# Moving the split of the block's last operand, GpSimd's sums and three steps of the mixer in a hybrid layer kernel

### What is the reference?

```python
h_in = rms_norm(x, pre_mix_norm_w)
proj = h_in @ w_in                          # q, k, v, output gate o, two gates, convolution value and gate
h_tilde = mlstm_chunkwise(q, k, v, i_pre, f_pre)        # 4 heads x 128, 16 chunks of 128 tokens
h_norm = (h_tilde - mean) * rsqrt(var + EPS)            # over each head: the head norm
y_mlstm = sigmoid(o_pre) * h_norm * mlstm_norm_w
y_conv = silu(layer_norm(causal_depthwise_conv(u)))     # u = value * sigmoid(gate), width 31
x = x + rms_norm(concat(y_mlstm, y_conv) @ w_out, post_mix_norm_w)
h2 = rms_norm(x, pre_mlp_norm_w)
a = relu(h2 @ w_ff1)                                    # 1024 -> 4096
x = x + rms_norm((a * a) @ w_ff2, post_mlp_norm_w)      # 4096 -> 1024
```

### What does the change do?

- At the change of blocks, ACT and DVE split the token operand of a slot (`high_x`, `low_x`) ahead of the slot's weights and, in slot 3, ahead of ACT's square and DVE's `combine`, instead of behind them. POOL's `combine_w1(17)` waits for the split of P5 instead of P4.
- POOL's last `combine_h2` moves from the end of phase b (behind `combine_w1(1)`) to behind `combine_w1(3)`, and its store on SP's queue from g = 0 to g = 2. The four operations of `combine_w1(0)` stand in rounds 10, 12, 14 and 16 instead of 10 to 13.
- In the second chunk ACT's `yc_high(1)` (with its wait for `th_out`) goes behind `denominators(1)` and `head_roots(1)`, DVE's `yc_low(1)` behind `normalise_heads(1)`, and the wait for `th_out` stands in `normalise_heads` ahead of the writing of y.
- In the last chunk (c = 15) PE makes `transpose_h2(12)` ahead of `transpose_y(15)`, and DVE's `low_x("P1")` goes behind `post_scale(14, 0)` and `post_scale(14, 1)`. In round 17 nothing but the place in the text changes for `prefetch["start"]`.

```diff
--- before.py
+++ after.py
@@ -1370,10 +1370,11 @@
                     scale_q(pool, c)
                 if c == NCH + 3:
                     prefetch["combine"](pool, 1)
-                if c >= 5 and c % 2 == 1:
+                elif c >= 5 and c % 2 == 1:
                     combine_h2(pool, (c - 5) // 2)
-                if NCH // 2 + 2 <= c < NCH // 2 + 6:
-                    prefetch["combine"](pool, 0, [c - NCH // 2 - 2])
+                if c % 2 == 0 and NCH // 2 + 2 <= c <= NCH:
+                    prefetch["combine"](pool, 0, [(c - NCH // 2 - 2) // 2])
+            late["last_sums"] = lambda pool: combine_h2(pool, NPAIR - 1)
 
         def tensor_parts(pe):
             def scores(c):
@@ -1469,11 +1470,13 @@
                         pe.wait_ge(sem["evac"][e], evacs(N_SLOTS - 1, e))
                 if c + 1 < NCH:
                     scores(c + 1)
+                if c == NCH + 1:
+                    prefetch["start"](pe, OPS[:1])
+                if c == NCH - 1:
+                    transpose_h2(c - 3)
                 if c < NCH:
                     transpose_y(c)
-                if c == NCH + 1:
-                    prefetch["start"](pe, OPS[:1])
-                if 3 <= c < NCH + 2:
+                if 3 <= c < NCH + 2 and c != NCH - 1:
                     transpose_h2(c - 3)
                 if 1 <= c <= NCH:
                     project(c - 1, 1)
@@ -1559,13 +1562,14 @@
 
         def scalar(act):
             do = scalar_parts(act)
-            for k in range(2):
-                act.wait_ge(sem["th_out"][k], 16 * th_stores(N_SLOTS - 1, k))
-            do["yc_high"](1)
             for c in range(1, NCH + 3):
                 if c < NCH:
                     do["denominators"](c)
                     do["head_roots"](c)
+                if c == 1:
+                    for k in range(2):
+                        act.wait_ge(sem["th_out"][k], 16 * th_stores(N_SLOTS - 1, k))
+                    do["yc_high"](1)
                 if c + 1 < NCH:
                     weights(act, c + 1)
                 if c + 1 < NCH:
@@ -1640,6 +1644,9 @@
                 link(nc.vector.tensor_tensor(s_h, rs_h, rden, ALU.mult))
                 if c >= 1:
                     dve.wait_ge(sem["y_t"], c)
+                if c == 1:
+                    for k in range(2):
+                        dve.wait_ge(sem["th_out"][k], 16 * th_stores(N_SLOTS - 1, k))
                 for h in range(H):
                     i = nc.vector.tensor_scalar(y_of(c)[:, h * P:(h + 1) * P], head_ps(2, h)[:, 0:HD],
                                                 aggr[:, 2 * h:2 * h + 1], s_h[:, h:h + 1], ALU.subtract, ALU.mult)
@@ -1707,11 +1714,12 @@
         def vector(dve):
             do = vector_parts(dve)
             prefetch["eps"](dve)
-            do["yc_low"](1)
             for c in range(1, NCH + 3):
                 if c < NCH:
                     do["update_state"](c)
                     do["normalise_heads"](c)
+                if c == 1:
+                    do["yc_low"](1)
                 if c + 1 < NCH:
                     exponents(dve, c + 1)
                 if c == NCH + 1:
@@ -1725,8 +1733,6 @@
                     do["weigh"](c + 1)
                 if c < NCH:
                     do["y_low"](c)
-                if c == NCH - 1:
-                    prefetch["low_x"](dve, "P1")
                 if c == NCH + 1:
                     prefetch["low_x"](dve, "P6")
                     do["sum_squares"](NCH - 1)
@@ -1737,6 +1743,8 @@
                 if 1 <= c <= NCH:
                     do["post_scale"](c - 1, 0)
                     do["post_scale"](c - 1, 1)
+                if c == NCH - 1:
+                    prefetch["low_x"](dve, "P1")
                 if c + 1 < NCH:
                     do["yc_low"](c + 1)
             late["evacuate"] = lambda: do["evacuate_h2"](NCH - 1)
@@ -1875,7 +1883,7 @@
 
         pool.wait_ge(sem["w1_in"], 16 * (g + 1))
         if g == NFP + 1:
-            pool.wait_ge(sem["xs_lo"], x_count("P4", 1, 1))
+            pool.wait_ge(sem["xs_lo"], x_count("P5", 1, 1))
         for i in parts:
             op, a, b = T_1[i]
             if g >= 1:
@@ -2104,7 +2112,7 @@
                 load_x(sp, "P3", 1)
             if g + 2 < NGRP:
                 load_w1(sp, g + 2)
-            if g == 0:
+            if g == 2:
                 late["store_sums"](NPAIR - 1)
             if g == NFP - 1:
                 load_x(sp, OPS[3], 1)
@@ -2157,6 +2165,8 @@
     def gpsimd(pool):
         for g in range(2, NGRP):
             combine_w1(pool, g)
+            if g == 3:
+                late["last_sums"](pool)
         for op in OPS_2[1:]:
             add_grains(pool, op)
         for i in range(0, 2 * NPAIR, 2):
@@ -2219,6 +2229,8 @@
                 nc.scalar.activation(c_1[:], ps1("P1", g), ACT.Copy).then_inc(sem["copy"], 1)
                 if g >= 1:
                     late_squares(g - 1)
+            if (g, s) in x_later:
+                high_x(act, x_later[(g, s)], 1)
             if g + 1 < NGRP:
                 high_w1(act, OPS[s - 1], g + 1)
             if s == 3:
@@ -2233,8 +2245,6 @@
                 relu_square(c_11, "11", "C11", g, quad("P1", g))
             if s == 7:
                 relu_square(c_21, "21", "C21", g, c_21[:])
-            if (g, s) in x_later:
-                high_x(act, x_later[(g, s)], 1)
 
         def late_squares(g):
             relu_square(c_7, "22", "C22", g, quad("P4", g))
@@ -2345,12 +2355,12 @@
                 gather("C22", c_7, c_7, "P5", g)
                 gather("V", c_x, c_x, "P5", g)
                 gather("C12", c_x, c_x, "P3", g)
+            if (g, s) in x_later:
+                low_x(dve, x_later[(g, s)], 1)
             if g + 1 < NGRP:
                 low_w1(dve, OPS[s - 1], g + 1)
             if s == 3 and g >= 1:
                 combine(g - 1)
-            if (g, s) in x_later:
-                low_x(dve, x_later[(g, s)], 1)
 
         def read(n):
```

### What did one profiled run look like?

The page is one execution under the profiler, slowest core; times in us unless marked ns, Lnnn a source line. Parts: engine busy times, 40 slices in busy tenths (PEclk is TensorE's granted clock), DMA queues, the critical chain, the costliest instruction groups (busy, mean ns, idle before and its releaser), DMA issues. The chain is left out here.

```text
span 2102.3 us, 26900 instructions
## 1 busy us (share of the span) xinstructions
PE 2071.3 (99%) x10031; PEld 1736.4 (83%) x10031; DVE 1441.7 (69%) x1993; ACT 914.2 (43%) x1557; POOL 412.9 (20%) x252
## 2 busy tenths in 40 slices
PE   9999999999999999899999899999999999999998
PEld 8897878879788888688888788888788888888887
DVE  6897999889467777876666866666654535624285
ACT  6632434343444445644555644554331313313163
POOL 0000000000002322332332322332263034400012
PEclk9999999999999999999999999999999999999999
DMA  5121212113556975855446655445766455443376
GB/s 202 31 86 52 63 41 86 46 49 108 181 181 186 269 232 172 265 179 157 138 147 188 228 165 163 140 139 178 256 230 241 170 200 195 165 167 134 140 251 219
DMA packets 254144, 338.55 MB, mean 161 GB/s; under 512 B 11584, under 2 KB 195648, under 8 KB 240192
## 3 DMA queue, kind: packets, MB, share of 16 engines
q1 hardware_dynamic: 221376, 315.80, 45.5%
q10 hardware_dynamic: 32384, 20.98, 3.2%
q0 software_dynamic: 256, 0.07, 0.0%
HBM read 225.58 MB, written 111.21 MB: 160 GB/s over the span
## 5 line engine op out<-in xcount | busy, mean ns | idle before, releaser
L1972 PE MATMUL psum<-x_hi,w_hi_P 128*128 128x512 f32 x896 | 351.2, 392 | 11.2 <-DVE x_lo L1916 8.5
L2190 PE MATMUL psum<-w_hi,hid_hi 128*128 128x512 f32 x896 | 348.7, 389 | 1.8 <-DVE hid_lo L2068 1.8
L1972 PE MATMUL psum<-x_lo,w_hi_P 128*128 128x512 f32 x896 | 350.3, 391 | 0.0
L1972 PE MATMUL psum<-x_hi,w_lo_P 128*128 128x512 f32 x896 | 350.2, 391 | 0.0
L2190 PE MATMUL psum<-w_hi,hid_lo 128*128 128x512 f32 x896 | 348.6, 389 | 0.0
L2190 PE MATMUL psum<-w_lo,hid_hi 128*128 128x512 f32 x896 | 348.6, 389 | 0.0
L2068 DVE TENSOR_TENSOR hid_lo<-hid_raw,hid_hi 128x1024 fp32r<-128x1024 f32 x112 | 176.6, 1613 | 207.0 <-ACT hid_hi L2063 207.0
L2063 ACT ACTIVATE hid_hi<-hid_raw 128x1024 fp32r<-128x1024 f32 x112 | 113.0, 1051 | 343.0 <-DMA hid_raw<-scratch_hid 342.9
L1885 POOL TENSOR_TENSOR w_raw<-w_raw 128x512 f32<-128x512 f32 x128 | 180.0, 1426 | 412.9 <-DVE w_lo_P L1898 367.7
L1898 DVE TENSOR_TENSOR w_lo_P<-w_raw,w_hi_P 128x512 fp32r<-128x512 f32 x224 | 182.6, 827 | 107.6 <-ACT w_hi_P L1894 104.6
L1894 ACT ACTIVATE w_hi_P<-w_raw 128x512 fp32r<-128x512 f32 x224 | 136.7, 628 | 255.8 <-PE psum L1972 250.4
(11 more groups left out here) (284 smaller groups left out, 3812.5 us busy)
## 6 DMA issues: line engine op xcount, KB each, us to landing
scratch_hid<-stage SPq DMA_DIRECT2D x224, 256.0 KB, 3.7
hid_raw<-scratch_hid SPq DMA_DIRECT2D x56, 1024.0 KB, 4.8
w_raw<-in_w SPq DMA_DIRECT2D x52, 1024.0 KB, 5.1
w_grain<-in_w SPq DMA_DIRECT2D x48, 512.0 KB, 5.3
x_raw<-scratch_h2s SPq DMA_DIRECT2D x14, 1024.0 KB, 8.4
w_raw<-in_w_in SPq DMA_DIRECT2D x22, 512.0 KB, 3.6
scratch_h2s<-h2s SPq DMA_DIRECT2D x8, 1280.0 KB, 10.7
scratch_qk<-qout ACTq DMA_DIRECT2D x16, 512.0 KB, 3.3
```

Source lines behind the costliest of these rows:

```text
L1972: mm = nc.tensor.matmul(psum[:, bank_1(op, g), :], l, r, start=kt == 0 and i == 0, stop=kt == 3 and i == 2)
L2190: mm = nc.tensor.matmul(psum[:, bank, :], l, r, start=f == 0 and k == 0, stop=f == NFP - 1 and k == 2)
```

### How fast was the old version?

| what | value |
|---|---|
| median of three runs | 2101.05 us |
| the profiled execution | 2104.1 us |
| span of its profile | 2102.3 us |
| mean granted clock of PE | 0.996 |
| PE busy | 2071.3 us (99%) |
| DVE, ACT, POOL busy | 1441.7, 914.2, 412.9 us |
| DMA | 338.55 MB, mean 161 GB/s |

### Faster or slower?

The kernel now needs 0.66% less time.

| | kernel before | kernel after |
|---|---|---|
| median of the runs side by side | 2101.56 us (2100.6 to 2102.28, 4 runs) | 2087.74 us (2087.39 to 2087.85, 4 runs) |
| profiled execution | 2104.1 us, span 2102.3 | 2087.39 us, span 2085.6 |
| PE busy in it | 2071.3 us | 2066.3 us |

The ratio is 0.9934, with a 95% interval of 0.9917 to 0.9951: the kernel is faster by 13.8 us. The forecast was 2086.2 us, with a range of 2082.0 to 2092.5.

The account below looks back on a forecast made before the run. PE was taken as the bound, busy 2071.3 of 2102.3 us, so only its 31.0 us of stands and their clock loss could go. Terms 7.85 + 2.7 + 0.8 + 0.2 + 3.3 = 14.85 us off 2101.05 gave 2086.2 us, range 2082.0 to 2092.5.

Parts of the forecast that it names:

- second chunk: Mixer's second chunk: y comes sooner and PE's 2.74 us wait for it goes; gain 2.7 us, bounds 2.0 and 2.74.
- GpSimd's sums in phase b: Chunk 12: weight operations in even rounds only shorten PE's wait for y; gain 0.8 us, bounds 0 and 0.9.
- last chunk to P2: Last chunk to the MLP: PE's stands go but it then waits at P2; gain 0.2 us, bounds -0.3 and 2.1.
- first pairs, with clock: MLP's first pairs: wait for C12 shrinks to 0.6 us, gaining 1.55 us, plus 1.72 us of clock; together 3.3 us.
- change of blocks to the end: Change of blocks: P5's stand and its clock loss, 9.25 us, go, less a new 1.4 us wait; gain 7.85 us.
- the sums stay slow: Change of blocks: the four sums of `combine(15)` still collide with GpSimd and take 1.6 to 1.8 us each.
- the new wait: Change of blocks: PE waits for C12's bank some 11 us after P5's start; 1.4 us, bounds 0 and 3.1.
- the rival on the slower side: Change of blocks: P5's transfer lands late, holding ACT and DVE; from about 1198 on, slower than 2101 us; chance 0.02.
- The step that ScalarE and VectorE set P2's date: Before P2: their work only changes order, so P2 starts about 860.3 instead of 860.50 and PE waits 2.5 us.
- no new wait: Change of blocks: sums run freely or POOL starts late enough, so no C12 wait; 2084.8 us, down to 2083; chance 0.13.
- P5 still late: Change of blocks: DVE or the transfer comes later, so the stand only shrinks; 2090 us, worst 2093; chance 0.10.
- the last chunk's gain kept: Last chunk to P2: P2's operand follows PE, giving 1.9 us more; 2084.3 us; chance 0.06.

Follow-up runs that it names:

- sums_first: Kernel after, but GpSimd's `combine_w1(17)` waits for the last sum of `combine(15)` instead of P5's split; 2087.8 us, ratio 0.9933.
- p1_later: Kernel after, but P1's split of block 0 moved behind the last roots on ScalarE and behind the residual on VectorE; 2085.2 us, ratio 0.9918.
- pool_behind_splits: Kernel after, but GpSimd's `combine_w1(1)` waits for P5's split of block 0; 2086.0 us, ratio 0.9924.
- the third group: Runs on a third chip, compared with 7 runs of the kernel before there (median 2102.5 us); the unchanged kernel after, run again, took 2085.8 us.

### Why was the prediction right, and where its terms were off?

The time and the direction were right, and so were the places of the waits that go and of the two that come. That the time came within 1.5 us is in part luck: against the profiled executions the terms are 1.85 us too small together, against the medians 1.0 too large. The terms, against the two profiled executions:

| step | predicted | measured | where it is read |
|---|---|---|---|
| second chunk | 2.7 | 3.5 | y(1) at 603.69 for 607.22 |
| GpSimd's sums in phase b | 0.8 | 1.3 | numerators of 15: 4.84 won in all |
| last chunk to P2 | 0.2 | 0.3 | P2: 5.10 won in all |
| first pairs, with clock | 3.3 | 2.8 | 7.9 won behind 896 |
| change of blocks to the end | 7.85 | 8.8 | 16.7 at the end |
| sum | 14.85 | 16.7 | spans 2102.3 and 2085.6 |

- **The change of blocks.** That the sums stay slow was right for three of the four (1.67 to 1.77 us, forecast 1.6 to 1.8), and so was the wait on C12 behind them. The Trainium skill ("GPSIMD Engine Reference", section 8, Key points) says that GpSimd contends with VectorE's instructions that have two SBUF inputs. `sums_first`, where VectorE's sums run ahead of GpSimd at 0.69 us each and GpSimd's operations take 1.42, bears this out. The gather of 1194.20 in the earlier trace rows, which the prediction took for one beside GpSimd, ran after GpSimd had ended; the gathers from 884.00 to 889.12 of the same trace did run beside it, at 0.67 and 0.68 us. The mis-sized term is the new wait: 0.74 us for 1.4 (the prediction's own dates, 1199.0 less 1197.7, give 1.3). The forecast had the weights' split and all of `combine(15)` slowed by GpSimd, at 1.1 and about 6 us; the split and the first sum took 0.68 each, although by the profile GpSimd had started 0.39 us ahead of that sum. The transfer of P5, the rival on the slower side, was near nothing: ScalarE stood 0.69 us for it.
- **The second chunk.** The forecast was bounded by PE's wait of 2.74 us, but PE itself came sooner: ahead of the scores it had stood 0.73 us at 602.91 in the profile of before and does not in that of after. The edit does not take this stand away, since in its own profile the 0.73 us stand again. But in the profiles of the three other kernels with one edit this stand is at most 0.2 us and the wait for y is 3.15, so the edit is worth 2.74 to 3.15 us, by when PE comes. VectorE's y came 3.53 us sooner, for 3.1 forecast.
- **GpSimd's sums.** Of the 1.3 us, 0.95 lie at chunk 12 for 0.8 forecast. The rest, 0.32, lies in the eighth chunk, where no edit works: there the profile of before has a wait for y of 0.18 us at 704.19 that the kernels with one edit do not have.
- **The last chunk.** The step that ScalarE and VectorE set P2's date was right to 0.1 us of gain: a wait of 2.23 us, for 2.5 forecast, takes up what is won, and the edit alone gains nothing. `p1_later` shows the reason at work, since the date moves with the place of P1's split.
- **The first pairs.** The stand for `c_x` and its clock came back in full, 2.15 and 1.72 us, for 3.3 forecast. What was missed is the longer stand at P1 of pair 1, 1.28 us for 0.55. It comes from the last chunk's edit by way of SP's queue, as that edit alone shows: with the store of h2 sooner, the weights of pair 1 are through the queue sooner, and GpSimd's `combine_w1(1)` falls beside the splits of P4 and P5. The forecast had followed that edit on ScalarE, VectorE and PE up to P2, but not its transposes to the store of h2 and to what is queued behind it; `pool_behind_splits` shows that the wait goes when GpSimd waits. The size of the loss is not fixed: 1.2 us in the first profile of the kernel after, 0.1 in the second.
- **The base.** The sum was 14.85 us, the profiled executions differ by 16.7 and the medians by 13.8, so the forecast lies 1.5 us below the time although its terms were too small together. What fits this is that it was taken from the median, while its clock terms were read from an execution 3.05 us above it. The runs of before lie 5 us apart (2099.9 to 2105.0, 22 runs on one chip) and those of after 0.5 and 0.6 (twice four runs, so less is known of them). The mean granted clock of the 22 runs of before goes with their time: two of 0.995 at 2104.5 on average, thirteen of 0.996 at 2103.4, six of 0.997 at 2102.6, one of 0.998 at 2099.9; single runs of neighbouring clocks overlap. In the third group the medians differ by 16.7 as well, but the intervals of the two ratios overlap, so 13.8 and 16.7 are not shown to differ. A forecast from a median may be off by the clock that the median does not hold.

The rivals: no new wait, P5 still late and the last chunk's gain kept did not come; the clock came back in full at 892 and at the change of blocks. Its fall behind the longer wait of P2 did come in five of the seven profiles that have this wait of 2.2 us, and where it could be followed, in `sums_first`, the waits behind it took it up, as the prediction had said.

### What carries over to other kernels?

Work out what an edit frees, and then for every engine what it now does beside whom: here GpSimd's operations, which came 3 to 4 us sooner when a store came sooner, cost up to 1.2 us at a place that no edit touched. Where a stand of TensorE goes, look for the next engine in the chain before counting the gain: the last chunk's 2 us went into P2's wait and were worth nothing. Take the terms of a sum from the execution against which the sum is made, and ask of every clock term whether other runs have it too.

### What did the runs show of the hardware?

*Whether the clock falls behind a stand is not settled by the stand's length.* In the fourteen profiles read, all four stands of 6.30 us were followed by the lower level (1.2 GHz), for 1.6 to 2.95 us of lost time. Of nineteen stands between 1.8 and 3.2 us eleven were, and the same stand goes both ways: that of y in the second chunk, 3.15 us in three of the kernels with one edit, was followed by a fall in two of them. First the clock of the last chunk's edit alone, then that of GpSimd's sums alone:

```profile
606.00:609.00 3.00, 2.10 (x7) 0.50 0.87 322
```

```profile
607.00:609.00 2.00, 2.00 (x10) 1.00 0.91 260
```

No stand of 1.3 us or less was followed by a fall. What decides in between, the runs do not show.

*GpSimd and VectorE slow each other.* Beside GpSimd a sum or difference of two operands in SBUF takes 1.67 to 1.78 us for 0.68, and GpSimd's operation 1.83 (7.32 / 4) for 1.42 (5.68 / 4); four of VectorE's splits beside it took 6.83 us for 4.63. In the second chunk an operation of VectorE with two SBUF inputs took 1.50 us beside GpSimd's `scale_q`, for 0.69 without; gathers, which have one operand in PSUM, keep 0.67 to 0.68.
